# One plain block instead of two at the head of the feed-forward, and token sums made from the tokens

**Trace summary.** How to read it: one execution, slowest core, us unless ns; L and a number is a source line. 1 busy time by engine, 2 the same in 40 slices (tenths; PEclk the granted TensorE clock), 3 DMA queues, 4 the chain that set the end, 5 groups by cost and what they waited for, 6 DMA issues and landing times.

```text
span 1029.2 us, 13894 instructions
## 1 busy us (share of the span) xinstructions
PE 1021.0 (99%) x4780; PEld 836.2 (81%) x4780; DVE 765.8 (74%) x906; ACT 526.0 (51%) x940; POOL 500.0 (49%) x350
## 2 busy tenths in 40 slices
PE   9999999999999999999999999999999999999997
PEld 7877788777888888888888888888888888888897
DVE  7988787888798787787787777865875765754658
ACT  7567745655677534334434355443555463653234
POOL 0000052343304797887887556444656555741221
PEclk9999999999999999999999999999999999999998
DMA  9111102102003667767767698568985564600004
GB/s 347 43 31 53 41 0 93 41 9 72 3 1 133 243 238 263 277 241 266 278 242 259 242 349 320 202 207 285 321 266 167 192 199 151 218 1 1 1 1 164
DMA packets 63980, 166.28 MB, mean 162 GB/s; under 512 B 6960, under 2 KB 9008, under 8 KB 61872
## 3 DMA queue, kind: packets, MB, share of 16 engines
q1 hardware_dynamic: 63088, 164.43, 45.7%
q10 hardware_dynamic: 832, 1.05, 0.3%
HBM read 115.12 MB, written 50.33 MB: 161 GB/s over the span
## 4 chain that ended last, share of the span: by engine, by line
PE 99%; DMA 0%; DVE 0%; ACT 0%; issue 0%; SPq 0%; DVEq 0%
PE bank L815 32%; PE bank L817 31%; PE bank L816 31%; PE bank L930 1%; PE bank L960 1%; PE bank L901 1%; PE bank L945 1%; PE bank L885 0%; DMA vec<-in_vectors 0%; PE bank L881 0%; DVE xT L2334 0%; PE bank L914 0%; PE bank L882 0%; PE bank L1154 0%; PE bank L1151 0%; PE bank L846 0%
## 5 line engine op out<-in xcount | busy, mean ns | idle before, releaser
L815 PE MATMUL bank<-h_hi,w_hi 128*128 128x512 f32 (+1 forms) x574 | 220.9, 385 | 0.1
L816 PE MATMUL bank<-h_lo,w_hi 128*128 128x512 f32 (+1 forms) x574 | 217.0, 378 | 0.0
L817 PE MATMUL bank<-h_hi,w_lo 128*128 128x512 f32 (+1 forms) x574 | 216.9, 378 | 0.0
L773 POOL TENSOR_TENSOR left_lo<-left_raw,left_hi 128x512 fp32r<-128x512 f32 x88 | 124.9, 1427 | 105.1 <-ACT left_hi L1532 104.8
L2161 DVE TENSOR_TENSOR right_lo<-right_raw,right_hi 128x512 fp32r<-128x512 f32 x88 | 119.0, 1366 | 56.5 <-ACT right_hi L1533 56.2
L815 PE MATMUL bank<-right_hi,left_hi 128*128 128x512 f32 x352 | 136.9, 389 | 0.0
L816 PE MATMUL bank<-right_lo,left_hi 128*128 128x512 f32 x352 | 136.9, 389 | 0.0
L817 PE MATMUL bank<-right_hi,left_lo 128*128 128x512 f32 x352 | 136.9, 389 | 0.0
L815 PEld LDWEIGHTS bank<-h_hi,w_hi 128*128 128x128 f32 x574 | 108.0, 188 | 28.4 <-issue 6.3
L817 PEld LDWEIGHTS bank<-h_hi,w_lo 128*128 128x128 f32 x574 | 108.0, 188 | 20.3
L816 PEld LDWEIGHTS bank<-h_lo,w_hi 128*128 128x128 f32 x574 | 108.0, 188 | 19.7 <-issue 0.5
(11 more groups left out here) (250 smaller groups left out, 2032.9 us busy)
## 6 DMA issues: line engine op xcount, KB each, us to landing
w_raw<-in_w_ff SPq DMA_DIRECT2D x28, 512.0 KB, 5.4
right_raw<-u_b SPq DMA_DIRECT2D x56, 256.0 KB, 4.4
w_set<-in_w_ff SPq DMA_DIRECT2D x26, 512.0 KB, 5.6
w_sums<-w_set SPq DMA_DIRECT2D x13, 1024.0 KB, 3.9
left_raw<-w_sums SPq DMA_DIRECT2D x48, 256.0 KB, 3.9
left_raw<-in_w_ff SPq DMA_DIRECT2D x40, 256.0 KB, 3.0
u_b<-u SPq DMA_DIRECT2D x16, 512.0 KB, 3.0
u_t<-usq SPq DMA_DIRECT2D x16, 512.0 KB, 6.4
```

The costliest lines, as they stand in the source:

```text
L773: pool.tensor_tensor(left_lo[o][:, :], left_raw[o][:, :], left_hi[o][:, :], ALU.subtract).then_inc(left_ready, 1)
L815: pe.matmul(o, whi, hh, start=first, stop=False, skip_group_check=onto)
L816: pe.matmul(o, whi, hl, start=False, stop=False, skip_group_check=onto)
L817: return pe.matmul(o, wlo, hh, start=False, stop=last, skip_group_check=onto)
```

**Timings so far.**

| what | value |
|---|---|
| median of three runs | 1031.58 us (1031.29 to 1032.45) |
| profiled execution: its own time / its span | 1030.97 us / 1029.2 us |
| mean granted TensorE clock, share of full | 0.997 |
| TensorE matmuls busy | 1021.0 us, 99% of the span, 4780 instructions |
| VectorE busy | 765.8 us, 74% |
| ScalarE busy | 526.0 us, 51% |
| GpSimd busy | 500.0 us, 49% |
| chain that ended last | PE 99% of the span |

**Computes.**

```python
h = rmsnorm(x, g_mix[i])
z = h @ w_in[i]
...
x = x + jnp.concatenate([y_lru, y_att], axis=-1) @ w_out[i]
h = rmsnorm(x, g_ffn[i])
x = x + jnp.square(jax.nn.relu(h @ w_ff1[i])) @ w_ff2[i]
gate = jax.nn.sigmoid(rmsnorm(x, g_ple[i]) @ w_ple_gate[i])
x = x + gate * (p[i] @ w_ple_proj[i])
```

**Change tried.** The constant for plain blocks goes from 2 to 1, so that 15 blocks use the seven products. `t1` to `t4` are made from the tokens `xT` with the gain applied in the same instruction, where they were made from four scaled copies of the tokens; only one copy, `x_scale`, is left. On VectorE the sums now stand ahead of the first block's relus. TensorE waits for all of `t1` and `t2` ahead of the first of the seven products. Places in memory and counts of semaphores follow.

```diff
-PLAIN = 2
+PLAIN = 1
...
-FIRST_FF = ((1, 2, 0, 3), (4, 5, 1, 2))
+FIRST_FF = ((1, 2, 4, 5),)
...
                     src = u_b21[g, e, :, i // 6, :]
                 sp.dma_start(right_raw[o][:, :], src).then_inc(ring_in[RING_SEM[o]], 16)
 
+            sp.wait_ge(main_done, A0 + 16)
+            load_w1(w1_pairs[0, 1], 1)
             spill_b22((0, 0, 1), u_b22[0, 0])
             sp.wait_ge(ff1_done, 4)
             load_w1(w1_pairs[1, 0], 0)
             spill_b11((0, 0, 1), u_b11[0, 0])
             spill_t12((0, 0, 1), u_t12[0, 0])
             spill_b21((0, 0, 1), u_b21[0, 0])
-            spill_b22((1, 0, 1), u_b22[0, 1])
-            sp.wait_ge(ff1_done, 8)
+            sp.wait_ge(w1_split, PRODUCTS)
             load_w1(w1_pairs[1, 1], 1)
             load_w2(w2_pairs[0, 0])
+            spill_b22((1, 0, 1), u_b22[0, 1])
             spill_b11((1, 0, 1), u_b11[0, 1])
             spill_t12((1, 0, 1), u_t12[0, 1])
...
             for b in range(PLAIN):
                 pe.wait_ge(w_split, 2 * (FF_FIRST + b + 1))
                 for hf in range(2):
-                    if b == 0:
-                        pe.wait_ge(main_free, A0 + (14, 16)[hf])
-                    elif hf == 1:
-                        pe.wait_ge(u_scaled, 2)
+                    if hf == 0:
+                        pe.wait_ge(main_free, A0 + 14)
                     for k, m in [(k, m) for k in range(KD) for m in range(2)]:
-                        if b == 0 and m == 0:
+                        if m == 0:
                             pe.wait_ge(ffn_ready, KD * hf + k + 1)
                         c = k * 256 + m * P
-                        n = (n1, n2)[b]
+                        n = (FF_FIRST + b) % 2
                         last = passes(bank[FIRST_FF[b][2 * hf + m]][:, :], w_hi[:, n, c:c + P], w_lo[:, n, c:c + P],
                                       h_hi[:, k, half(hf)], h_lo[:, k, half(hf)], k == 0, k == KD - 1)
                         if k == KD - 1:
                             last.then_inc(ff1_done, 1)
                         if b == 0 and hf == 0 and m == 1 and k == 6:
                             sum_rows(SS_FFN + 1, acc, 7)
+            pe.wait_ge(t_ready[1], LT)
+            pe.wait_ge(t_ready[2], LT)
             for i in range(PRODUCTS):
-                if i < 4:
-                    pe.wait_ge(u_scaled, (3, 7, 4, 8)[i])
-                if i < 4:
-                    pe.wait_ge(t_ready[(2, 2, 1, 3)[i]], LT)
-                if i == 6:
-                    pe.wait_ge(t_ready[4], LT)
-                product(2, i)
-            for b in range(3, FF_BLOCKS):
+                if i in (1, 3):
+                    pe.wait_ge(u_scaled, 2 if i == 1 else 1)
+                if i in (3, 6):
+                    pe.wait_ge(t_ready[(3, 4)[i // 6]], LT)
+                product(PLAIN, i)
+            for b in range(PLAIN + 1, FF_BLOCKS):
                 for i in range(PRODUCTS):
                     if i == 0:
                         pe.wait_ge(u_scaled, 4 * b - 1)
                     elif i < 4:
-                        pe.wait_ge((u2_made, c12_made, c21_made)[i - 1], b - 2)
+                        pe.wait_ge((u2_made, c12_made, c21_made)[i - 1], b - PLAIN)
                     product(b, i)
 
             for s in range(STEPS):
...
             def ffn_scale(k, hf):
 
                 act.wait_ge(main_free, A0 + 8 * hf + k + 1)
-                if hf == 1 and k >= LT:
-                    act.wait_ge(h_ready, H_PLE)
-                act.activation(raw_h(k, hf), xT[:, k, half(hf)], ACT.Copy, scale=v_ffn[:, k:k + 1]
+                act.activation(x_scale[:, k, :], xT[:, k, half(hf)], ACT.Copy, scale=v_ffn[:, k:k + 1]
                                ).then_inc(ffn_scaled, 1)
 
             def ffn_square(k, hf):
...
-            piece_free(act, 10)
-            high(2 * FF_FIRST + 2)
-            high(2 * FF_FIRST + 3)
             root(SS_FFN + 1, 7, r_ffn, D)
-            for k in range(KD):
-                ffn_scale(k, 1)
-
-            def first_part(b):
-                act.wait_ge(u_scaled, 4 * b + 1)
-                act.activation(u22[:, 0, :], u22[:, 0, :], ACT.Square).then_inc(u_squared, 1)
...
+            first, second = (PLAIN, 0, 1), (PLAIN + 1, 0, 1)
+            t_high_part(1, (0, 1))
+            act.wait_ge(main_done, A0 + 16)
+            act.wait_ge(w_split, 2 * (FF_FIRST + 1))
+            w1_high_part(first, 1, 32, 0)
+            t_high_part(1, (2, 3))
+            t_high_part(2, (0, 1))
+            square_b22((0, 0, 1))
+            w1_high_part(first, 1, 32, 1)
+            w1_high_part(first, 1, 32, 2)
+            t_high_part(2, (2, 3))
+            square_b12((0, 0, 1))
+            w1_high_part(first, 1, 32, 3)
+            w1_high_part(first, 1, 32, 4)
+            t_high_part(3)
+            first_bank(first)
+            t_high_part(4)
+            for hf in range(2):
+                act.wait_ge(u_scaled, 4)
+                act.activation(bank[4 + hf][:, :], r_ffn[:, half(hf)], ACT.Copy).then_inc(r_banked, 1)
             square_b11((0, 0, 1))
-            t_high_part(1, (0, 1))
-            act.wait_ge(ff1_done, 4)
-            act.wait_ge(w_split, 2 * (FF_FIRST + 2))
-            w1_high_part((2, 0, 1), 0, 32, 0)
-            square_b21((0, 0, 1))
-            t_high_part(1, (2, 3))
-            t_high_part(2)
-            for i in range(1, 5):
-                w1_high_part((2, 0, 1), 0, 32, i)
-            first_part(1)
-            t_high_part(3)
-            for hf in range(2):
-                act.activation(bank[4 + hf][:, :], r_ffn[:, half(hf)], ACT.Copy).then_inc(r_banked, 1)
-            t_high_part(4)
             act.wait_ge(t_ready[3], LT)
             for i in range(5, PRODUCTS):
-                w1_high_part((2, 0, 1), 0, 32, i)
-            first_bank((2, 0, 1))
-            square_b11((1, 0, 1))
-            square_b21((1, 0, 1))
-            ff_block((2, 0, 1), 1, 32, False)
-            ff_block((3, 0, 1), 0, 64)
-            with act.Fori(1, 6) as g:
-                ff_block((2, g, 2), 1, 32 * g + 32)
+                w1_high_part(first, 1, 32, i)
+            square_b21((0, 0, 1))
+            ff_block(first, 0, 32, False)
+            with act.Fori(0, 6) as g:
+                ff_block((2, g, 2), 1, 32 * g + 64)
                 ff_block((3, g, 2), 0, 32 * g + 64)
-            ff_block((14, 0, 1), 1, 32 * 7)
+            ff_block((14, 0, 1), 1, 32 * 8)
             first_bank((15, 0, 1))
             step_high(0)
             step_high(1)
...
             att_low(1)
             for g in range(3, 9):
                 add_a(g)
+            link(dve.tensor_scalar(minus_ffn, v_ffn[:, 0:LT], -1.0, None, ALU.mult))
             for k in range(KD - 1):
                 add_a(9 + k)
                 ffn_low(k, 0)
...
 
             def t_make(i, k):
 
-                n11, n12, n21, n22 = (raw[0][1][:, k, :], raw[0][0][:, k, :], raw[1][1][:, k, :], raw[1][0][:, k, :])
+                n12 = x_scale[:, k, :]
                 if i == 3:
-                    dve.wait_ge(ffn_scaled, LT + k + 1)
-                    ins = dve.tensor_tensor(t_raw[3][:, k, :], n22, n12, ALU.subtract)
+                    dve.wait_ge(ffn_scaled, k + 1)
+                    dve.wait_ge(main_free, A0 + LT + k + 1)
+                    src, scale, other, op = (LT + k, 0), v_ffn[:, LT + k:LT + k + 1], n12, ALU.subtract
                 elif i == 1:
-                    dve.wait_ge(ffn_ready, k + 1)
-                    dve.wait_ge(ffn_scaled, KD + k + 1)
-                    ins = dve.tensor_tensor(t_raw[1][:, k, :], n12, n11, ALU.subtract)
+                    dve.wait_ge(t_made[3], k + 1)
+                    dve.wait_ge(main_free, A0 + KD + k + 1)
+                    src, scale, other, op = (k, 1), minus_ffn[:, k:k + 1], n12, ALU.add
                 elif i == 2:
-                    dve.wait_ge(ffn_ready, LT + k + 1)
                     dve.wait_ge(t_made[1], k + 1)
-                    ins = dve.tensor_tensor(t_raw[2][:, k, :], n22, t_raw[1][:, k, :], ALU.subtract)
+                    src, scale, other, op = (LT + k, 0), v_ffn[:, LT + k:LT + k + 1], t_raw[1][:, k, :], ALU.subtract
                 else:
-                    dve.wait_ge(ffn_ready, KD + LT + k + 1)
                     dve.wait_ge(t_made[2], k + 1)
-                    ins = dve.tensor_tensor(t_raw[4][:, k, :], n21, t_raw[2][:, k, :], ALU.subtract)
+                    dve.wait_ge(main_free, A0 + KD + LT + k + 1)
+                    src, scale, other, op = (LT + k, 1), v_ffn[:, LT + k:LT + k + 1], t_raw[2][:, k, :], ALU.subtract
+                ins = dve.scalar_tensor_tensor(out=t_raw[i][:, k, :], in0=xT[:, src[0], half(src[1])], scalar=scale,
+                                               in1=other, op0=ALU.mult, op1=op)
                 ins.then_inc(t_made[i], 1)
 
             def t_low(i, k):
...
-                else:
-                    sum_t1((1, 0, 1))
-                    sum_t2((1, 0, 1))
```

(134 more changed lines are left out.)

24 lines of the change are left out of this document (6 added, 18 removed).

**Outcome.** Change in run time: +1.6%.

The changed kernel takes 1048.17 us (median of five runs, 1047.84 to 1049.06), the kernel before 1032.09 us in the same session (1031.29 to 1032.45). The ratio is 1.016, with a 95% interval of 1.0147 to 1.0174: 16.1 us slower. The profiled execution of after has a span of 1046.0 us, that of before 1029.2 us.

What follows compares the result with a forecast made beforehand. The prediction took TensorE, its matmuls one after another, to bound the kernel. It summed 1031.6 - 2.7 + 6.1 + 2.0 + 1.5 = 1038.5 us, with a range of 1034.5 to 1043.5 us.

Steps and rivals of the forecast that it cites:

- Twelve matmuls are saved, 2.7 us: TensorE, first block turned from plain (96 matmuls) to seven-product (84): 12 x 0.2266 = 2.7 us less, all on the path.
- TensorE then waits for the sums: After the plain block, near 311.9 us, TensorE waits for t1 and t2; VectorE has 26 instructions ahead, to 318.0 us.
- The wait is 6.1 us by VectorE's undisturbed instructions: Before the first seven-product block: VectorE's 10.6 + 6.2 = 16.8 us of work leaves TensorE idle 6.1 us.
- 2 us more for contention with GpSimd and the hand-over through ScalarE: VectorE's queue for t1 and t2: 2 us added for two-bank hand-over idling and low parts slowed while GpSimd works.
- 1.5 us afterwards, by GpSimd's lost head start and by the plain block's last relus: After the first wait: GpSimd's weight low parts lose their head start, late relus hold up the fifth product; 1.5 us added.
- An idle TensorE could lower its clock, unpriced: TensorE's idle time could lower its granted clock; no size given, only the range leans upwards for it.

**Why the prediction was right in direction and wrong in size.**

The kernel became 16.1 us slower, and the main cause is VectorE's queue, lengthened by GpSimd's work beside it. With one plain block gone, TensorE reaches the first seven-product block at 311.9 us, and VectorE, working without a gap, has the operand sums `t1` and `t2` ready only at 322.15 us: 10.3 us of idle time. That TensorE is idle there was shown by giving it 45 more matmuls (10.2 us) in the gap: the kernel took 1049.1 us against 1048.2 us. The rest is a second idle time of 4.6 us at the next block and 3.9 us of low clock behind the two, less 2.7 us of saved matmuls.

- *Twelve matmuls are saved, 2.7 us.* Right: 4768 instructions instead of 4780, and the plain block ends at 311.9 us as forecast.
- *TensorE then waits for the sums, because VectorE has 26 instructions to do up to the last low part of `t2`.* Right, and it decided the direction. (The forecast put all 26 ahead of that low part, which is the last of them, and took 0.66 us for a sum where its division, 5.38 / 8, gives 0.67: about 0.2 us in all.)
- *The wait is 6.1 us by VectorE's undisturbed instructions.* Nearly right, and not by luck: with three quarters of GpSimd's work on that block's weights left out the wait was 5.7 us and the queue was through at 317.7 us, where 318.0 was forecast.
- *2 us more for contention with GpSimd and the hand-over through ScalarE.* Mis-sized: the wait was 10.3 us, 4.6 us more than with three quarters of GpSimd's work left out. The forecast saw low parts with both inputs in SBUF stretched in the kernel before, and put a round 2 us on it without carrying it to each of the sums, which have the same kind of inputs. They took up to 1.78 us instead of 0.74, and the queue ahead of them was late by 1.3 us. Sums on a quarter of their columns left a wait of 4.9 us, now paced by ScalarE's copies into the banks; so the hand-over lay just behind the queue and added nothing to it. The Trainium skill (SBUF — State Buffer, Who interferes with whom) states that a VectorE instruction with two SBUF inputs contends with a GpSimd instruction that reads SBUF, and that one with at most one such input does not, outside certain fast modes. The trace agrees: 0.74 to 1.78 us for the first kind, 0.67 to 0.68 us for low parts that read a PSUM bank, in the same stretch.
- *1.5 us afterwards, by GpSimd's lost head start and by the plain block's last relus, which come late and hold up the fifth product.* This step failed most. The fifth product did not wait; a second idle time of 4.6 us came at the next block, with 2.4 us of low clock behind it. The links were the ones named: the chain that ended last there ran from the late relus through ScalarE, GpSimd's weight sums and ScalarE again to VectorE, which waited 4.32 us. Cutting its GpSimd part alone, by moving three of ScalarE's instructions ahead, gave 1047.2 us and left the block's start at 347.8 us: GpSimd's work now lay beside VectorE's low parts of `t4`, the plain block's token sums came 2.6 us later, and their store held VectorE until 344.4 us, where it had held it until 340.6. Moving the token sums too brought the idle time down to 1.6 us and the kernel to 1044.1 us. That rest did not go away: from the first sum to that point VectorE was busy 40.1 of 43.2 us. So the forecast had the links and not their price, and behind them lay VectorE with both blocks' work in one queue. (It took 1.3 us for one of GpSimd's low parts; the row it read shows 1.53 us for another instruction, while low parts with nothing beside them took 1.26.)
- *An idle TensorE could lower its clock, unpriced.* It did, at both places: 1.5 and 2.4 us along its timeline, a term that the sum put at nothing. The first was hidden, since with the 45 matmuls in the gap the clock held and the time was the same; that the second counts in full fits the account of TensorE's timeline, but no run tested it by itself.

The forecast was 6.9 us of loss, and 9.2 us were missing: 2.2 us in the first idle time (10.3 against 8.1), 3.1 us in the second (4.6 against 1.5) and 3.9 us of clock. The range, to 1043.5 us, was too narrow because these terms were added as small corrections to a queue that had no room for any of them.

What stays open: how much of the remaining 12.7 us (1044.1 against 1031.4 us) would go if GpSimd's work were kept off VectorE's two-SBUF-input instructions in the whole stretch and the hand-over shortened. That was not tried. Nor was the other half of the change by itself: two plain blocks with the new form and place of the sums. And the first of the seven products reads only `h`, but it writes bank 0, one of the two through which the high parts of `t1` and `t2` pass. Whether it could run in the idle time with another bank was not tried either.

**What to carry to other kernels.**

A redundant block on the engine that bounds the kernel can be the cover under which the others prepare its successor; before it is taken out, add up the whole queue of the engine that prepares, from its last fixed point to the last thing waited for, and price each instruction that contends with another engine with what it can lose to it (here up to 1.0 us on 0.74). When one wait is cut and the time stays, look for the chain behind it and for what the cut itself made longer, and read the busy share of the engine in between: at 40 of 43 us, reordering had little left to gain. An idle bounding engine can be proven with added work that nothing reads.

**What was not expected of the hardware.**

TensorE's granted clock fell to 0.50 of full in the 10.3 us of idle time, and matmuls then started 0.43 us apart (four steps from 322.81 to 324.52) instead of 0.2266: the lower of the two levels, 1.2 of 2.4 GHz. It fell again behind 4.6 us of idle time, and stayed at 1.00 behind one of 1.6 us. A longer idle time did not cost more: behind 10.3 us the first twelve matmuls lost 1.5, 2.1 and 2.5 us in three of the kernels, behind 5.7 us they lost 2.5 us. The Trainium skill (TensorE: Matmul & The Clock Gate, Wait — 56ns, not 53.3ns?) gives 426.7 ns from start to start for 512 columns at the lower level, and the trace agrees; at the upper level it gives 215.7 ns, where this kernel's matmuls, each with its own weight load, stood 226.6 ns apart, so the measurement is used here.

VectorE and GpSimd look as if they took turns, not as if they slowed each other's rate. The sum at 319.77 us began 0.04 us behind a GpSimd low part: the low part kept its 1.26 us, to 320.99 us, and the sum took 1.78 us, to 0.56 us behind that. GpSimd's next low part, begun at 320.96 us while the sum was in work, took 1.72 us. Two sums that began just ahead of a GpSimd instruction, at 309.10 and 315.61 us, kept 0.74 us, and those GpSimd instructions took 1.83 and 1.72 us. So which of the two loses goes by which began first. This is a reading of a few rows, in which GpSimd's times are rough; no run tested it by itself.
